# Raw input rows and the first unit of both feed-forwards, with the norm put in behind the products

**Profile.** How to read it: one execution, slowest core, us unless ns; L and a number is a source line. 1 busy time by engine, 2 the same in 40 slices (tenths; PEclk the granted TensorE clock), 3 DMA queues, 4 the chain that set the end, 5 groups by cost and what they waited for, 6 DMA issues and landing times.

```text
span 1432.3 us, 19467 instructions
## 1 busy us (share of the span) xinstructions
PE 1184.6 (83%) x7703; PEld 873.0 (61%) x7703; DVE 615.8 (43%) x1240; ACT 475.5 (33%) x767; POOL 7.6 (1%) x54
## 2 busy tenths in 40 slices
PE   5888878666674676757997789999999888999998
PEld 5665465232341332414774448999998645999986
DVE  4563652101010010103845576655546566665543
ACT  5552621000000000002623254644434456555541
POOL 1000000000000000000000000000000000000000
PEclk9997888887797878879997678999999988999999
DMA  8542767999999999999565333955454670766520
GB/s 301 180 175 67 278 230 302 430 429 429 429 431 430 428 431 429 429 422 400 198 226 185 117 119 108 297 184 177 177 206 177 241 280 9 237 194 200 194 89 30
DMA packets 121775, 368.65 MB, mean 257 GB/s; under 512 B 9890, under 2 KB 56141, under 8 KB 110926
## 3 DMA queue, kind: packets, MB, share of 16 engines
q1 hardware_dynamic: 120604, 367.26, 66.9%
q10 hardware_dynamic: 1074, 0.08, 0.1%
HBM read 366.28 MB, written 1.05 MB: 256 GB/s over the span
## 4 chain that ended last, share of the span: by engine, by line
PE 62%; DMA 20%; DVE 11%; ACT 4%; issue 2%; SPq 1%; DVEq 0%; ACTq 0%
PE ps L1840 59%; DMA more<-in_w_up_dram 8%; DMA more<-in_w_gate_dram 6%; DMA more<-in_w_down_dram 5%; DVE st L33 2%; PE ps L1844 2%; DVE ring_r L33 2%; DVE R_c L33 2%; SPq L674 1%; DVE X_c L33 1%; ACT X_c L33 1%; DVE R_a L33 1%; ACT R_a L33 1%; DVE sc L33 1%; ACT R_c L33 0%
## 5 line engine op out<-in xcount | busy, mean ns | idle before, releaser
L1840 PE MATMUL ps<-hT_r,ring_r 128*128 128x256 f32 x864 | 244.1, 283 | 0.0
L1840 PE MATMUL ps<-ring,xg 128*32 128x512 f32 x640 | 139.5, 728 | 121.2 <-DMA more<-in_w_gate_dram 78.3
L1840 PEld LDWEIGHTS ps<-ring,xg 128*32 128x32 f32 x640 | 36.8, 130 | 216.6 <-issue 216.6
L1840 PEld LDWEIGHTS ps<-hT_r,ring_r 128*128 128x128 f32 x864 | 166.4, 193 | 0.0
L33 DVE TENSOR_TENSOR ring_r<-ring,W_c_r 128x1024 fp32r<-128x1024 f32 x94 | 115.2, 1225 | 93.7 <-ACT W_c_r L33 89.8
L1840 PE MATMUL ps<-R_c_r,W_c_r 128*128 128x256 f32 x608 | 153.1, 284 | 0.0
L33 DVE TENSOR_TENSOR ring_r<-ring,X_c_r 128x1024 fp32r<-128x1024 f32 x88 | 107.8, 1225 | 92.5 <-ACT X_c_r L33 89.6
L1840 PE MATMUL ps<-R_c_r,X_c_r 128*128 128x256 f32 x576 | 146.8, 283 | 0.0
L1840 PE MATMUL ps<-more,xg 128*32 128x512 f32 x384 | 135.9, 730 | 0.0
L33 ACT ACTIVATE W_c_r<-ring 128x1024 fp32r<-128x1024 f32 x94 | 99.6, 1060 | 87.9 <-PE ps L1840 83.4
L33 DVE TENSOR_TENSOR x<-x,ps 128x512 f32<-128x512 f32 x36 | 24.8, 688 | 229.9 <-PE ps L1840 229.6
(11 more groups left out here) (280 smaller groups left out, 1901.3 us busy)
## 6 DMA issues: line engine op xcount, KB each, us to landing
ring<-in_ada_w_dram SPq DMA_DIRECT2D x24, 2048.0 KB, 8.0
ring<-in_w_gate_dram SPq DMA_DIRECT2D x20, 2048.0 KB, 16.9
ring<-in_w_up_dram SPq DMA_DIRECT2D x20, 2048.0 KB, 18.6
ring<-in_w_down_dram SPq DMA_DIRECT2D x20, 2048.0 KB, 17.0
more<-in_w_gate_dram SPq DMA_DIRECT2D x12, 2048.0 KB, 26.1
more<-in_w_up_dram SPq DMA_DIRECT2D x12, 2048.0 KB, 27.6
more<-in_w_down_dram SPq DMA_DIRECT2D x12, 2048.0 KB, 25.9
ring<-in_ffn_gate_dram SPq DMA_DIRECT2D x22, 1024.0 KB, 5.5
```

Source lines behind the costliest of these rows:

```text
L1840: return pe.matmul(out, lhsT, rhs, start=start, stop=stop, skip_group_check=True)
```

**Starting point.**

| what | value |
|---|---|
| time, median of 3 runs | 1432.36 us (1427.9 to 1437.37) |
| time of the profiled execution | 1434.03 us |
| its span | 1432.3 us |
| TensorE busy | 1184.6 us, 83% |
| VectorE busy | 615.8 us, 43% |
| ScalarE busy | 475.5 us, 33% |
| mean granted TensorE clock | 0.885 of full speed |
| HBM read | 366.28 MB, 256 GB/s over the span |

**Reference program.**

```python
# first block
h = rmsnorm(x, attn_norm_g)              # x * rsqrt(mean(x*x) + eps) * g
proj = h @ w_in                          # gla q, k, v, r, lr; moba q, k, v; mem q
mem_h = rmsnorm(mem, mem_norm_g)
mem_k, mem_v = split(mem_h @ w_mem_kv)
x = x + mix @ w_out
x = x + hierarchical_moe(rmsnorm(x, ffn_norm_g), ...)
# second block, layers l = 0, 1
mod = silu(c) @ ada_w[l] + ada_b[l]      # sh1, sc1, g1, sh2, sc2, g2 of 1024 each
h = rms_norm(x, norm_mix[l]) * (1 + sc1) + sh1
x = x + g1 * (mixer(h) @ w_out[l])
h = rms_norm(x, norm_ffn[l]) * (1 + sc2) + sh2
x = x + g2 * ((silu(h @ gate[l]) * (h @ up[l])) @ down[l])
```

**Modification.**

- The rows `x` and `mem` are turned as they landed. The squares are taken later on ScalarE, and the reciprocal root comes in when the products leave PSUM: as a column scale in `evacuate`, and for the transposed products `gqk` as a spread row `rxS`, by VectorE.
- In each feed-forward, unit 0 is computed from `xaH`, `xaL`: the residual times the gain `A8`, without the norm, with the shift as two more columns (256 and 257). `folded` multiplies the product by the spread reciprocal root `rbS`, and adds the shift's column as a bias. Units 1 to 10 use `hH`, `hL` as before.
- The sums of squares are eight 256-column matmuls in four column groups (`summed`), copied to SBUF and closed by two one-column products (`closed`).
- The ada run of the first feed-forward goes ahead of unit 6, the turning back in the second into units 3 to 6 (bank 7). Squares go to `hn` and scratch to other places.

```diff
@@ -174,13 +174,13 @@
     def ffn(self, l, turn_run, run):
         self.first["gu", l] = len(self.chunks)
         for u in range(11):
+            if u == 6 and turn_run:
+                self.ada(("f", len(self.chunks)))
             k = self.load("gu", l, u)
-            for q in (0, 2, 1, 3) if u == 0 else range(4):
+            for q in (0, 2, 1, 3) if u < 2 else range(4):
                 self.feed(k, q)
-            if u == 2:
+            if u == 8:
                 self.close(("f", len(self.chunks)))
-            if u == 0 and turn_run:
-                self.ada(("n", l, 3))
...
+        tmp4 = lambda f: RRc[:, 10240 + 256 * (f % 4):10496 + 256 * (f % 4)]
+        sqx = lambda f: hn[:, f // 4, 256 * (f % 4):256 * (f % 4) + 256]
+        shift_of = lambda l: modc[:, l, 3, :].unsqueeze(2).to_broadcast([128, 8, 2])
+        fixed = st[:, 122:126]
+        gate0, up0 = (5, 7), (0, 1)
...
-            def norm(dst, src, ss, ready, junk=None):
+                    copy(dst[:, a, :], ps[bs[a]][:, 0:dst.shape[2]], scale=1.0 if rstd is None else rstd[:, a:a + 1], up=s_ev)
+
+            def squares(src, ss):
                 for a in range(2):
-                    for sem_, n in ready[a]:
-                        act.wait_ge(sem_, n)
-                    S(act_op, (junk or dst)[:, a, :], src[:, a, :], ACT.Square, accum_out=ss[:, a:a + 1], up=s_ss)
-                act.wait_ge(*C.next(s_rs))
-                copy(dst[:, 1, :], src[:, 1, :], scale=ss[:, 1:2], up=s_hn1)
+                    S(act_op, junk[:, a, :], src[:, a, :], ACT.Square, accum_out=ss[:, a:a + 1], up=s_ss)
...
             def modulated(l, which, n, ready, hooks={}):
                 for f in range(8):
                     act.wait_ge(*ready(f))
-                    if f >= 4:
-                        act.wait_ge(s_sqd, 8 * n + f - 3)
-                    S(act_op, sq(f), xT[:, f, :], ACT.Square, up=s_sq)
+                    S(act_op, sqx(f), xT[:, f, :], ACT.Square, up=s_sq)
+                act.wait_ge(s_sqd, 8 * n + 8)
+                copy(sc[:, 0:256], ps[6][:, 0:256], up=s_sqc)
                 hooks.get(-1, lambda: None)()
                 for f in range(8):
                     act.wait_ge(s_mtD, 8 * n + f + 1)
-                    S(act_op, hH[:, f, :], RRc[:, 256 * (f % 4):256 * (f % 4) + 256], ACT.Identity,
+                    S(act_op, hH[:, f, :], tmp4(f), ACT.Identity,
                       bias=modc[:, l, which, f:f + 1], up=s_tH)
                     hooks.get(f, lambda: None)()
...
-            norm(hn, x, st[:, 24:26], [[(s_x, 32)], []])
+            S(act_op, st[:, 122:123], ones[:, 0:1], ACT.Square)
             act.wait_ge(s_cols, 1)
             feed = Feed(lambda i: begin(i, XF), side)
-            turn_parts(hH, g_attn, 0, [0, 1, 2, 3], {2 * i + 1: lambda i=i: feed.ahead(i) for i in range(3)})
+            for c in range(8):
+                act.wait_ge(s_tp, 2 * (c % 4) + 2)
+                if c >= 4:
+                    act.wait_ge(s_tL, c - 3)
+                copy(hH[:, c, :], x_block(c), scale=g_attn[:, c:c + 1], up=s_tH)
+                if c in (1, 3, 5):
+                    feed.ahead(c // 2)
...
+            feed.product(first["gqk"], 4, lambda: None)
+            act.wait_ge(s_x, 32)
+            squares(x, ss_x)
+            for i in range(2):
                 feed(first["mqk"] + i)
+            act.wait_ge(s_mem, 16)
+            squares(memv, ss_mem)
+            for i in range(2, 4):
+                feed(first["mqk"] + i)
+            act.wait_ge(*C.next(s_rs))
+            feed.then[first["mqk"] + 3] = ends("mqk", mqk, [0, 1], work_qk(), ss_x)
             turn_parts(mH, g_mem, 8, [2, 3, 5, 6], {2 * i + 1: lambda i=i: feed.ahead(first["mkv"] + i) for i in range(2)})
             act.wait_ge(s_cols, 3)
             S(act_op, cs[:, :], cnd, ACT.Exp, scale=-1.0, up=s_rowx)
...
-                def back(k0):
-                    for k in (k0, k0 + 1):
-                        act.wait_ge(s_xo, k + 1)
-                        copy(xo[:, k // 2, 512 * (k % 2):512 * (k % 2) + 512], ps[(0, 1, 4, 5)[k]][:, :], up=s_xoa)
+                def entry():
+                    act.wait_ge(s_a8, l + 1)
+                    copy(xaH[:, :, 256:258], shift_of(l), up=s_xh)
+                    for f in range(8):
+                        act.wait_ge(s_xd, added + f + 1)
+                        copy(xaH[:, f, 0:256], xT[:, f, :], scale=A8[:, f:f + 1], up=s_xh)
+                        if f:
+                            S(act_op, sqx(f - 1), xT[:, f - 1, :], ACT.Square, up=s_sq)
+                    S(act_op, sqx(7), xT[:, 7, :], ACT.Square, up=s_sq)
+                    feed.ahead(first["gu", l] + 4)
+                    act.wait_ge(s_sqd, 8 * n + 8)
+                    copy(sc[:, 0:256], ps[6][:, 0:256], up=s_sqc)
+                    feed.ahead(first["gu", l] + 5)
+                    for f in range(8):
+                        act.wait_ge(s_mtD, 8 * n + f + 1)
+                        S(act_op, hH[:, f, :], tmp4(f), ACT.Identity, bias=modc[:, l, 3, f:f + 1], up=s_tH)
+                        if f == 3:
+                            feed.ahead(first["gu", l] + 6)
...
+            def rstd(ss):
                 dve.wait_ge(*C.next(s_ss, 2))
                 root(ss, 1024, up=s_rs)
-                V(ts, dst[:, 0, :], src[:, 0, :], ss[:, 0:1], None, ALU.mult, up=s_hn0)
 
...
-                root_parts(var, ps[6][:, 0:2], 1024, y, q)
+                dve.wait_ge(s_sqs, n + 1)
+                root_parts(var, ps[6][:, 256:258], 32 * 1024, y, q)
                 V(stt, out=rb, in0=q.unsqueeze(2).to_broadcast([128, 2, 128]), scalar=0.5625,
                   in1=y.unsqueeze(2).to_broadcast([128, 2, 128]), op0=ALU.add, op1=ALU.mult, up=s_rb)
+                hooks.get(-1, lambda: None)()
                 dve.wait_ge(s_rsb, n + 1)
 
...
-            feed.product(first["gqk"], 4, lambda: None)
+            def then_gqk():
+                dve.wait_ge(s_rxt, 1)
+                V(dve.tensor_copy, rxS, ps[2][:, 0:256])
+                dve.wait_ge(s_use, first["gqk"] + 4)
+                for j in range(4):
+                    V(stt, out=(gqT if j < 2 else gkT)[:, j % 2, :], in0=ps[4 + j][:, 0:256],
+                      scalar=0.125 if j < 2 else 1.0, in1=rxS, op0=ALU.mult, op1=ALU.mult, up=s_gqe)
+                dve.wait_ge(s_lrp, 1)
+                V(tt, lrT[0:16, :], ps[3][0:16, 0:256], rxS[0:16, :], ALU.mult, up=s_lr)
+
+            feed.product(first["gqk"], 4, then_gqk)
+            rstd(ss_x)
+            V(dve.tensor_copy, rx, ss_x.unsqueeze(2).to_broadcast([128, 2, 128]), up=s_rx)
             feed.then[first["mqk"] + 3] = ends(work_qk())
-            norm(memv, memv, st[:, 26:28])
...
@@ -1753,12 +1810,43 @@
             out_proj(1, (g_sub, 1.0 - (0.8 - 0.6)), hL_m, XFc)
 
             def ffn(l, n):
+                def folded():
+                    dve.wait_ge(s_use, first["gu", l] + 4)
+                    for i in range(2):
+                        V(dve.tensor_copy, fixed[:, i:i + 1], ps[gate0[i]][:, 256:257])
+                        V(tt, sc[:, 256 * i:256 * i + 256], ps[gate0[i]][:, 0:256], rbS, ALU.mult, up=s_fz)
+                    for i in range(2):
+                        V(dve.tensor_copy, fixed[:, 2 + i:3 + i], ps[up0[i]][:, 256:257])
+                        V(tt, sc[:, 512 + 256 * i:768 + 256 * i], ps[up0[i]][:, 0:256], rbS, ALU.mult)
+
+                def entry():
+                    def low(f):
+                        dve.wait_ge(s_xh, 9 * l + f + 2)
+                        V(stt, out=xaL[:, f, 0:256], in0=xT[:, f, :], scalar=A8[:, f:f + 1], in1=xaH[:, f, 0:256].bitcast(FP),
+                          op0=ALU.mult, op1=ALU.subtract, up=s_xl)
+
+                    prepare(l, 3, g_ffn2[l], up=s_a8)
+                    dve.wait_ge(s_xh, 9 * l + 1)
+                    V(tt, xaL[:, :, 256:258], shift_of(l), xaH[:, :, 256:258].bitcast(FP), ALU.subtract, up=s_xl)
+                    add_xT(modc[:, l, 2, :], n - 1, first["gu", l], lambda f: low(f - 1) if f else None)
+                    low(7)
+                    feed.ahead(first["gu", l] + 4)
+                    modulated(l, 3, n, hL_ff, {-1: lambda: feed.ahead(first["gu", l] + 5),
+                                               3: lambda: feed.ahead(first["gu", l] + 6),
+                                               8: lambda: V(dve.tensor_copy, rbS, ps[6][:, 0:256])})
+
...
@@ -1953,20 +2036,31 @@
                     for f in range(8):
                         free[bank[f]] = C.next(s_xd)
 
-            def modulated(n, before, after=lambda: None):
+            def summed(n, sq):
                 take(6)
                 for f in range(8):
                     pe.wait_ge(s_sq, 8 * n + f + 1)
-                    for a in range(2):
-                        t = mm(ps[6][:, a:a + 1], sq(f)[:, 128 * a:128 * a + 128], ones[:, 0:1], f == 0 and a == 0, f == 7)
-                    t.then_inc(s_sqd, 1)
-                before()
```

(139 more changed lines are left out.)

63 lines of the change are left out of this document (27 added, 36 removed).

**Outcome.** Faster: a run takes 1.0% less time than it did.

The changed kernel takes 1419.22 us (median of 4 runs, 1415.75 to 1420.54) against 1433.76 us before (4 runs): a ratio of 0.9899, 95% interval 0.986 to 0.9938, so 14.5 us faster. The profiled execution's span went from 1432.3 to 1417.8 us.

The account below looks back on a forecast made before the run. TensorE was taken to bound the kernel at both feed-forwards, except where it waits for a norm, and to wait for ScalarE and VectorE at the start. Gains 6 + 5.5 + 4 + 2 = 17.5 us gave 1415 us, range 1404 to 1425.

Parts of the forecast that it names:

- Start: First stage: first transposes near 7.4 us instead of 13.65, since raw rows are turned and the norm comes behind the products; 6 us gained.
- The shift carries through the experts: Expert stage, filled by transfers: these start when earlier weights are used up, so the start's gain should carry through.
- Two other norms with cheaper sums: The two norms outside the feed-forwards get the same cheaper sums, less one copy and two matmuls: 1 us each, 2 together.
- First feed-forward: Entry gap of 10.5 us filled by unit 0; sums, closing and spreading, moved ada run and waiting cost 5.0: about 5.5 gained.
- Second feed-forward: Entry gap of 9.1 us; transposes moved at some 2.5 us, sums, closing and spreading at 2.2: 4 us gained.
- The way in which it could end slower: Doubled block work around each entry holds back weight splits of units 1 and 2, and recycled banks delay the start: 1438 us.
- The other fear: First stage: recycled banks make it wait for the late scaling; part of the 1438 us case.

**Why the prediction was right on the whole and wrong in its parts.**

The main cause of the measured 14.5 us (interval 8.9 to 20 us) is the first stage: in the profiled executions its experts' weights are asked for 12.8 us earlier. With the start's part of the change alone the kernel took 1425.77 us (ratio 0.9929, about 10 us less; 7.1 by the medians), and with the second block's part alone 1431.84 us (ratio 0.9997, nothing). The two parts so give 8 to 11 us. The rest of the 14.5 has no shown cause; the interval allows for it. The prediction said 17.5 us in all, with 6 at the start and 11.5 in the second block. That the total came near was luck: its misses had opposite signs. In the traces its own terms measured 12.8, 3.2, 0.9 and -6.9 us, 10.0 together, and 4.6 us more came in stretches for which it had no term.

- **Start, predicted 6 us, measured 12.8.** The step itself was right: the first transposes moved from 13.65 to 7.22 us and wait for the input's transfer alone. Two terms were left out. First, TensorE had run its first 24 product matmuls 0.21 us apart, not 0.12, after a run of transposes with waits between; the changed kernel's first product goes at full pace, which is some 2.3 us (24 times 0.096). Second, and larger: turning the small rows (gains and biases) through separate columns of one bank takes away a wait for VectorE, 3.5 us in the kernel before, and a stretch at a mean granted clock of 0.88. With that one part put back the kernel took 1426.93 us, 7.7 us more than the changed kernel; the experts' weights came at 137.7 us, which leaves 7.1 of the 12.8 us for the norm and the pace, near the predicted 6. The prediction did not speak of this part, though the diff shows it.
- **The shift carries through the experts, right.** It was 12.8 us at their start and 13.8 at their end, although this stage is filled by transfers.
- **Two other norms with cheaper sums, predicted 2 us gained, measured 6.6 lost at the first and 0.3 lost at the third.** The cheaper sums are real: 16 passes take 1.2 to 1.9 us where 32 took 3.9 to 4.0. But a new argument order put the ada run (a conditioning product of 16 matmuls) ahead of the sums at the first norm, and that run waited 4.33 us for its weights and took 2.87. From the last add to the first high part it took 13.8 us for 7.2. With the run put behind the sums it took 7.2 us again, and the kernel 1416.15 us. So even there the cheaper sums gained nothing over the kernel before, and neither did they at the third norm (9.4 us for 9.1 from the first square to the first high part). The prediction read the new `modulated` as the old one with cheaper sums; the call site was in the diff's context, unchanged, with another meaning.
- **First feed-forward, predicted 5.5 us, measured 3.2.** The entry gained 7.7 us. Back came 2.0 in unit 4, where the ada run of the entry now stands (2.3 was predicted), and 2.4 in units 1 to 3, which were not in the sum.
- **Second feed-forward, predicted 4 us, measured 0.9.** Its own terms (9.1 less 2.5 and 2.2) give 4.4. The entry gained 6.3. Turning the residual back cost 1.9 us in units 3 to 6 (2.5 was predicted). Units 1 and 2 took 13.3 and 12.8 us for 11.3 each, 3.5 us that the sum had not.
- **The way in which it could end slower, partly right.** The prediction feared that the doubled block work at the entries would hold back the weight splits of units 1 and 2. They were held back, by 2.2 us in the first and 3.5 in the second feed-forward, but with VectorE's eight low writes left out the kernel took 1419.16 us, the same. (ScalarE's half of the doubled work was never left out; in the second feed-forward the trace shows it done 9 us before unit 1 begins.) With the fold left out, which puts the norm into unit 0's product, unit 2 fell back to 11.3 us in both: the product goes from VectorE to ScalarE and back before either takes up the next weights. ScalarE idles for the fold's result, 2.4 us in the first feed-forward and 2.8 in the second, and then loads a table for 1.28 us; the load is there without the fold too. What makes unit 1 long was not isolated. The trace shows its first blocks 1.1 us apart at VectorE's pace of writing `hT` and its low part, and a wait of 0.7 us for a weight split that stands behind all eight blocks; in the kernel before, unit 0 stood at that place. The other fear, that reused PSUM banks would make the first stage wait for the late scaling, did not come true: that stage got shorter, and TensorE's two largest waits for VectorE in it were 6.7 and 3.4 us where they had been 6.3 and 3.4.

The Trainium skill's ScalarE: Activation LUTs, section "What ACT_TABLE_LOAD costs", puts a load at some 1283 ns; the trace agrees with 1.28 us. The Trainium skill's Perfetto Trace Analysis, section "Tensor Engine Instruction (MATMUL, LD_WEIGHTS)", says that the queues of VectorE and ScalarE are strictly first in, first out. By that rule a weight split that is ready waits for the fold ahead of it, and the kernel without the fold agrees: in the second feed-forward unit 2's wait of 1.2 us was gone.

**What to carry to other kernels.**

When a norm is folded in behind a product, follow the time two units further: what the entry gains can come back where the put-off work stands in the queues of the engines that prepare the next weights (here 9.9 of 14 us, with the work that was moved). When a helper's arguments change meaning, read every call that the diff leaves alone, and ask what each of its engines will then wait for in order. And look for the short waits of TensorE for some small copy: a wait of 2.4 us put back here cost 5 us or more.

**What the runs showed of the hardware.**

A wait cost more than its length here. With a wait of 2.43 us put back at the small rows, the mean granted clock of the stretch around it was 0.79 (part of it at 1.2 GHz instead of 2.4), and the next products came 5.2 us later. The same code in the second mixer took between 72.2 and 78.1 us over the profiled executions. Before and after the change (76.7 and 72.4 us) the mean granted clock was 0.84 and 0.77 in one part of it, and 0.90 and 1.00 in the next.

From 14 to 24.4 us of the kernel before, the granted clock's column shows 1.00 while its 256-column product matmuls stood 0.21 us apart; from 24.67 us on they stood 0.12 apart with the same 1.00. In these lines it stands behind POOL's share:

```profile
14.00:24.40 10.40, 8.64 (x39) 7.38 (x38) 7.80 (x12) 8.79 (x14) 0.00 (x0) 1.00 1.04 397
24.40:33.00 8.60, 8.60 (x74) 8.60 (x73) 6.20 (x15) 5.13 (x7) 0.00 (x0) 1.00 0.83 290
```

There the distance of the matmuls is the better witness. The Trainium skill's TensorE: Matmul & The Clock Gate, section "Wait — 56ns, not 53.3ns?", gives the distance of back-to-back matmuls as their columns over 1.2 GHz, or over 2.4 GHz plus some 2.5 ns; an estimate by that for 256 columns is 213 and 109 ns. This case's trace has 213 and 117: it agrees at the lower clock, and at the higher one the measured 117 holds.
